# Layer 2's attention: probabilities stay unnormalised, and the gate is multiplied by transposed reciprocal sums, two tiles at a time

## The chip, the cores and the metric

One core of a Trainium2 chip runs the whole program in one launch. The metric is the device time of an execution in microseconds. Of the kernel before, three runs and one profiled execution are at hand. PE is TensorE, DVE is VectorE, ACT is ScalarE, POOL is GpSimd and SP is the queue that issues the transfers.

## What is computed

The reference is a stack of three layers over 512 tokens of width 1024 (and, in the first, 256 context tokens): windowed attention with sinks (A below), multi-head latent attention (B), and a block that joins neighbourhood attention and an mLSTM (C and D). The change lies in B alone, which for each block of 128 queries computes

```
s = (einsum('bqhd,bkhd->bhqk', qn_b, kn_all)
     + einsum('bqhr,bkr->bhqk', qr_b, kr_all)) * scale      # 16 heads, 768 keys
p = softmax(s, axis=-1)
o = einsum('bhqk,bkhd->bqhd', p, v_all)
y = (o * silu(g)) @ w_o
x = x + gate * y
```

The softmax divides each row of exponentials by its sum. That sum belongs to a query and a head, so the division may be made on the probabilities, on the output `o`, or on the gate `silu(g)` that `o` is multiplied by.

## The kernel before

The layers run one after the other on all engines; every engine has its own list of instructions, written out in program order, and they meet through semaphores. Nothing reorders them: what waits on an engine holds up all that is written behind it.

Attention is worked through in **tiles** `m`. A tile is 128 queries of one pair of heads, so it holds two **units** `n = 2m` and `n = 2m+1`, one per head. Layer B has 8 pairs of heads and 4 tiles for each, 32 tiles and 64 units (`A_END` to `B_END`). For each unit:

- PE makes the scores (`scores`, products at L658): 3 products of 256 columns against the context keys and 3 of 512 against the other keys. They land in one of two double banks.
- DVE takes the row maximum (L1999) and turns it into the bias of the exponential (L2000), both in `negmax`.
- ACT makes the exponentials (`exps`, L1267) from PSUM into SBUF, and with them the row sum in `STAT[:, 2]`.
- DVE normalises (`normalise`): the reciprocal of the sum (L1981), then all 768 columns of the unit times it (L1982), which signals `probs_ready`.
- PE transposes the probabilities in six blocks of 128x128 (`turn`, L779) into banks 4 and 5. It waits for `probs_ready` and for `turned_read`, which says that ACT has taken the unit before out of these banks.
- ACT copies the turned block to SBUF (`turned`, L1276) and signals `turned_read`.
- PE multiplies values and turned probabilities for both units of a tile (`weigh_values`, L791: 12 products, of which the profile records 24) into bank 6, columns by tile, rows by head. After the fourth tile of a pair DVE multiplies bank 6 by the gate in `OG` (`gate_output`, L1989).

`attend` on PE writes, for tile m: scores of 2m, turn of 2(m-1), scores of 2m+1, turn of 2(m-1)+1, the values of tile m-2, and then a **filler**, a projection for the next pair of heads (L675): 6 products of 512 columns in the first of the four tiles, 3 of 512 in the second, 3 of 256 in the third, none in the fourth. ACT takes a filler out of its bank (L1433), DVE makes the low part of it (L2158).

On DVE `attend` writes for tile m: the gate of tile m-3 if it ends a pair, negmax of 2m, the low part of a filler, negmax of 2m+1, and the two normalisations of tile m.

Behind the last tile the output projection of B starts (L675 again). Its right-hand side is the gated output, split by ACT (L1297) into a high part and by DVE (L2178) into a low part; the first product of each k waits for both.

Of the kernel before, what the change touches and what calls it, by code (L numbers as in the profile page):

```python
# [7 lines left out]
P = 128  # L8
# [24 lines left out]
ALU = mybir.AluOpType  # L33
# [255 lines left out]
def build(nc, wstream, cst, rope, cols, x_in, ctx_in, vbias, rpb_band, rows_dram, out):  # L289
# [15 lines left out]
    with es:  # L305
# [97 lines left out]
        QRAWB, COSB, KRF = PPT[:, 2560:3072], PPT[:, 3072:3584], PPT[:, 3584:4352]  # L403
        CKR, SQCK, RSK = LOC_[:, 0:768], LOC_[:, 768:1536], LOC_[:, 1536:2304]
        OB = [tiles(R1, KD, S), tiles(R1[:, KD * S:], KD, S)]
        def ada_buffer(layer, b):

            return LOC_[:, 5376:5888]
# [57 lines left out]
        def each_token(ap):  # L466
# [15 lines left out]
        kr_high = sem("rope_keys_high")  # L482
        kr_split, kr_in, qb_in = sem("rope_keys_split"), [sem("rope_keys_in0"), sem("rope_keys_in1")], [
            sem("rope_queries_in0"), sem("rope_queries_in1")]
        qr_hi, qr_lo = sem("roped_query_high"), sem("roped_query_low")
        cos_done, rope_sum = sem("cos_done"), sem("rope_sum")
        kz_done, q_lo = sem("keys_split", ), sem("q_low")
# [100 lines left out]

        def is_c(n):
            return n >= 2 * B_END  # L590

        def score_bank(n):

# [46 lines left out]
        def _(pe):  # L640
# [123 lines left out]
            def scores(n):  # L764
# [5 lines left out]
                    mm = sum_of(score_bank(n)[:, c0:c0 + width], products)  # L770
                mm.then_inc(s_ready, 1)

            def turn(n):
                u = units[n]
                pe.wait_ge(p_ready, n + 1)
                if n >= 1:
                    pe.wait_ge(pt_read, n - 1 if is_c(n) else n)
                for i in range(len(u["values"])):
                    mm = pe.transpose(turned_bank(n)[:, i * P:i * P + P], probs(n)[:, i * P:i * P + P], ident)  # L779
                mm.then_inc(pt_ready, 1)  # L780
# [15 lines left out]
            def attend(m0, m1, pair_ready, fillers, behind=1, values_first=False, drained=True):  # L796
                before = list(opened)

                def banks_read(first, *banks):
                    for b in banks if first else ():  # L800
                        last = max((tasks[n][1] for n in before if tasks[n][0] == b), default=0)
                        if last:
                            pe.wait_ge(acc_read[b], last)

                for m in range(m0, m1 + behind + 1):
                    if m < m1:
                        if units[2 * m]["pair_first"]:
                            pair_ready(units[2 * m]["pair"])
                        banks_read(m == m0, 0, 1)
                        scores(2 * m)  # L810
                    if m0 <= m - behind < m1:
                        banks_read(m - behind == m0, 4, 5, 6)
                        turn(2 * (m - behind))
                    ahead = values_first or m == m1
                    if ahead and m0 <= m - behind - 1 < m1:
                        weigh_values(m - behind - 1)
                    if m < m1:
                        banks_read(m == m0, 2, 3)
                        scores(2 * m + 1)
                    if m0 <= m - behind < m1:  # L820
                        turn(2 * (m - behind) + 1)
                    if not ahead and m0 <= m - behind - 1 < m1:
                        weigh_values(m - behind - 1)
                    if m < m1 or values_first:
                        for name in fillers(m):
                            make(name)

                pe.wait_ge(exp_done, 2 * m1)
                pe.wait_ge(pt_read, 2 * m1)
                if drained:  # L830
                    pe.wait_ge(o_read, group_of[m1 - 1] + 1)
# [284 lines left out]
        def _(act):  # L1116
# [154 lines left out]
            def turned(n):  # L1271
                m, w = n // 2, P * len(units[n]["values"])
                act.wait_ge(pt_ready, n + 1)
                if m >= 2:
                    act.wait_ge(pv_done, m - 1)
                act.activation(turned_probs(m, n % 2)[:, 0:w], turned_bank(n)[:, 0:w], ACT.Copy).then_inc(pt_read, 1)  # L1276

            def attend(m0, m1, evacs, feeds=None):

# [473 lines left out]
        def _(dve):  # L1753
# [220 lines left out]
            def normalise(n):  # L1974
# [4 lines left out]
                if u["sink"] is not None:  # L1979
# [2 lines left out]
                dve.tensor_scalar(probs(n)[:, 0:w], probs(n)[:, 0:w], STAT[:, 4, i:i + 1], None,  # L1982
                                  ALU.mult).then_inc(p_ready, 1)

            def gate_output(m):

                u = units[2 * m]
# [4 lines left out]
            def attend(m0, m1, others, later=None):  # L1992
# [13 lines left out]

                early = m0 == 0
                for m in range(m0, m1 + 2):
                    if not early and m0 <= m - 3 and units[2 * (m - 3)]["out"] is not None:
                        gate_output(m - 3)  # L2010
                    if m < m1:
                        negmax(2 * m)
                    if m0 < m <= m1:
                        others(m - 1)
                    if m < m1:
                        negmax(2 * m + 1)
                        normalise(2 * m)
                    if early and m0 <= m - 2 < m1 - 1 and units[2 * (m - 2)]["out"] is not None:
                        gate_output(m - 2)
                    if m < m1:  # L2020
                        normalise(2 * m + 1)
                    if later and m0 < m <= m1:
                        later(m - 1)
                gate_output(m1 - 1)

            def others_a(m):
# [997 lines left out]
```

## Time and profile before

| | us |
|---|---|
| median of 3 runs | 1164.02 |
| the runs | 1162.57 to 1164.15 |
| profiled execution, span from first to last instruction | 1164.7 |
| PE busy | 1102.9 (95%) |
| DVE busy | 726.2 (62%) |
| ACT busy | 652.1 (56%) |
| POOL busy | 416.5 (36%) |

The profiled execution is given by its span alone; it is 0.7 us above the median of the runs. Durations of PE's products overlap (they are pipelined), so a product's own duration is longer than the time after which the next one starts. In the timeline below, the first number of a row is the start and the second the time from that start to the end of the last instruction of the row, in microseconds; `xN` is how many instructions were merged, and the square bracket is idle time of that engine before them with what ended it.

### The profile page before, as it was taken

The numbers are of one execution on the slowest core, as the hardware profiler recorded it, in microseconds if no ns is written. First come the engines' busy times: TensorE is split into PE (matmuls) and PEld (weight loads), VectorE is DVE, ScalarE is ACT, GpSimd is POOL, SyncE is SP. The second block draws the span as 40 slices with busy tenths as digits, with TensorE's granted clock in tenths as the row PEclk, the third lists the DMA queues.
The fourth block names the chain that finished last, engine by engine and source line by source line (L and its number), as shares of the span: only waits on it lengthen the run. The fifth ranks groups of instructions, "written<-read, shape, count | busy, mean of one in ns | idle before, by whom it ended". The sixth has DMA issues, their size and how long they took to land.

```text
span 1164.7 us, 20187 instructions
## 1 busy us (share of the span) xinstructions
PE 1102.9 (95%) x7408; PEld 899.2 (77%) x7408; DVE 726.2 (62%) x1584; ACT 652.1 (56%) x1363; POOL 416.5 (36%) x513
## 2 busy tenths in 40 slices
PE   4899999999998899999999999999999999999996
PEld 0587787878886589888688887798878777888785
DVE  5475665766668725463688788745766775427745
ACT  4614455545556525653577777846567753457733
POOL 1643112111220243676400001416653335456781
PEclk9899999999999999999999999999999999999999
DMA  8732343513113631131201101052312404213112
GB/s 353 270 144 64 111 171 104 187 64 145 46 28 122 228 105 37 37 108 38 57 10 37 64 10 36 13 164 72 87 37 87 150 19 127 91 55 117 47 37 73
DMA packets 34253, 109.33 MB, mean 94 GB/s; under 512 B 4516, under 2 KB 7076, under 8 KB 33772
## 3 DMA queue, kind: packets, MB, share of 16 engines
q1 hardware_dynamic: 34156, 108.05, 27.6%
q8 instruction: 60, 0.98, 0.3%
q14 instruction: 37, 0.30, 0.1%
HBM read 101.39 MB, written 2.11 MB: 89 GB/s over the span
## 4 chain that ended last, share of the span: by engine, by line
PE 77%; DVE 10%; ACT 5%; issue 3%; POOL 3%; DMA 2%; SPq 0%; POOLq 0%; DVEq 0%; ACTq 0%
PE PS L675 31%; PE PS L658 15%; PE PS L791 8%; PE PS L779 7%; PE PS L975 6%; PE PS L1043 3%; PE PS L710 2%; DMA AF<-wstream 2%; PE PS L876 1%; PE PS L691 1%; DVE AD L2364 1%; ACT AF L1267 1%; POOL AR L2545 1%; DVE AF L1982 1%; POOL AR L2561 1%
## 5 line engine op out<-in xcount | busy, mean ns | idle before, releaser
L2545 POOL TENSOR_TENSOR AR<-AF,AR 128x256 fp32r<-128x256 f32 x396 | 301.7, 797 | 596.3 <-ACT AR L1144 596.3
L675 PE MATMUL PS<-AR 128*128 128x512 f32 (+1 forms) x2208 | 450.4, 360 | 4.7 <-POOL AR L2545 1.4
L675 PEld LDWEIGHTS PS<-AR 128*128 128x128 f32 x2208 | 364.0, 189 | 71.8 <-issue 9.7
L658 PE MATMUL PS<-AR 128*128 128x256 f32 (+4 forms) x1284 | 245.5, 327 | 6.7 <-ACT AF L1267 1.7
L658 PEld LDWEIGHTS PS<-AR 128*128 128x128 f32 (+1 forms) x1284 | 180.3, 190 | 42.1 <-issue 21.7
L1276 ACT ACTIVATE AF<-PS 128x512 f32<-128x512 f32 (+3 forms) x192 | 124.6, 649 | 101.1 <-PE PS L779 97.0
L1267 ACT ACTIVATE AF<-PS,AF 128x512 f32<-128x512 f32 (+3 forms) x192 | 140.8, 734 | 27.1 <-DVE AF L2341 18.3
L779 PE MATMUL PS<-AF 128*128 128x128 f32 x864 | 127.7, 275 | 8.3 <-DVE AF L1982 5.7
L1144 ACT ACTIVATE AR<-AF 128x1024 fp32r<-128x1024 f32 x99 | 103.4, 1052 | 41.4 <-PE PS L975 27.9
L779 PEld LDWEIGHTS PS<-AF 128*128 128x128 f32 x864 | 100.2, 140 | 32.6 <-issue 15.5
L791 PE MATMUL PS<-AF 128*64 128x128 f32 x1728 | 115.8, 279 | 3.1 <-DVE AF L1989 2.2
L2003 DVE CUSTOM_DVE_ANT_0 PS<-PS,AF 128x512 f32<-128x512 f32 (+2 forms) x96 | 68.6, 714 | 74.5 <-PE PS L658 73.2
L1982 DVE TENSOR_SCALAR AF<-AF 128x512 f32<-128x512 f32 (+3 forms) x192 | 104.8, 546 | 6.9
L791 PEld LDWEIGHTS PS<-AF 128*64 128x64 f32 x1728 | 92.8, 137 | 19.7 <-issue 15.8
L1999 DVE TENSOR_REDUCE AF<-PS 128x1 f32<-128x768 f32 x64 | 61.2, 956 | 17.9 <-PE PS L658 15.9
L975 PE MATMUL PS<-AR 128*128 128x512 f32 x288 | 66.7, 392 | 0.2 <-issue 0.2
L975 PEld LDWEIGHTS PS<-AR 128*128 128x128 f32 x288 | 53.8, 188 | 12.1 <-issue 1.0
L710 PE MATMUL PS<-AF 128*12 128x512 f32 x288 | 45.3, 644 | 17.8 <-DMA AF<-wstream 14.7
L2561 POOL TENSOR_TENSOR AR<-AF,AR 128x256 fp32r<-128x256 f32 (+2 forms) x40 | 44.3, 1114 | 25.2 <-ACT AF L1187 24.6
L2061 DVE SCALAR_TENSOR_TENSOR AF<-PS,AF 128x256 f32<-128x256 f32 (+1 forms) x48 | 25.3, 527 | 38.2 <-PE PS L1043 19.3
L2572 POOL TENSOR_TENSOR AF<-AF 128x512 f32<-128x512 f32 x15 | 19.5, 1302 | 74.2 <-ACT AF L1223 73.2
L1043 PE MATMUL PS<-AR 128*128 128x512 f32 x168 | 39.9, 393 | 2.0 <-POOL AR L2656 1.1
(213 smaller groups left out, 1136.4 us busy)
## 6 DMA issues: line engine op xcount, KB each, us to landing
AF<-wstream SPq DMA_DIRECT2D x171, 512.0 KB, 5.1
AF<-x_in SPq DMA_DIRECT2D x2, 1024.0 KB, 8.9
AD<-rows SPq DMA_DIRECT2D x4, 512.0 KB, 5.8
out<-AF SPq DMA_DIRECT2D x16, 128.0 KB, 1.9
AF<-AF SPq DMA_DIRECT2D x28, 64.0 KB, 2.0
AF<-rpb_band SPq DMA_DIRECT2D x8, 224.0 KB, 4.9
BIAS<-rpb_band SPq DMA_DIRECT2D x8, 224.0 KB, 4.7
AF<-ctx_in SPq DMA_DIRECT2D x1, 1024.0 KB, 5.8
```

The source lines that it names most:

```text
L658: mm = pe.matmul(out, stationary, moving, start=i == 0, stop=i == len(products) - 1)
L675: mm = pe.matmul(out[:, 0:t1 - t0], a, b, start=k == 0 and i == 0, stop=k == nk - 1 and i == 2)
L779: mm = pe.transpose(turned_bank(n)[:, i * P:i * P + P], probs(n)[:, i * P:i * P + P], ident)
L791: mm = pe.matmul(bank[6][64 * h:64 * h + 64, u["o0"]:u["o0"] + P], u["values"][i], turned_probs(m, h)[:, i * P:i * P + P], start=i == 0, s ...
L975: mm = pe.matmul(out, a, b, start=c == order[0] and r == 0 and i == 0, stop=c == order[-1] and r == 1 and i == 2)
L1043: mm = pe.matmul(out, a, b, start=k == 0 and i == 0, stop=k == KD - 2 and i == 2)
L1144: act.activation(weight(name)[:, 0, :], raw(c), ACT.Copy).then_inc(hi_done, 1)
L1267: act.activation(probs(n)[:, 0:u["c1"] - u["c0"]], score_bank(n)[:, u["c0"]:u["c1"]], ACT.Exp, bias=STAT[:, 1, i:i + 1], scale=-1.0 if is_ ...
L1276: act.activation(turned_probs(m, n % 2)[:, 0:w], turned_bank(n)[:, 0:w], ACT.Copy).then_inc(pt_read, 1)
L1982: dve.tensor_scalar(probs(n)[:, 0:w], probs(n)[:, 0:w], STAT[:, 4, i:i + 1], None, ALU.mult).then_inc(p_ready, 1)
L2003: ins = dve.tensor_tensor_reduce(s, s, u["bias"], -SCALE_A, NSINK[:, h:h + 1], ALU.add, ALU.min, STAT[:, 1, i:i + 1])
L2545: ins = pool.tensor_tensor(w[:, 1, at:at + 256], raw(c)[:, at:at + 256], w[:, 0, at:at + 256].bitcast(F32), ALU.subtract)
```

## The change

In layer B the two normalisations of a tile are gone: PE turns the exponentials as they are, as soon as ACT has made them (`exp_done` in place of `probs_ready`). Instead:

- `invert(m)` on DVE takes the reciprocals of the two sums of a tile and spreads each over 64 columns, a block of 128x128 in a ring of four (`INV`). It is written behind negmax of 2(m+1)+1.
- `turn_sums(i)` on PE transposes two such blocks, of tiles i and i+1, into the 256 columns of banks 4 and 5 that the probabilities leave free (`INV_T`). Now the rows are the two heads' 64 channels each and the columns the queries, as in the gate. It is written into the turn of unit 2(i+2)+1, ahead of that unit's own six transposes; the last pair is turned behind the last unit's.
- ACT copies these 256 columns to SBUF (`INV_ROWS`) behind the copy of the unit itself, and only then signals `turned_read`. It does so for 15 of the 16 pairs of tiles.
- `scale_gate(j)` on DVE multiplies 256 columns of the gate in `OG` by them, at the head of its tile 4+2j, ahead of `gate_output`. The last one reads PSUM directly, between the low parts of the output's first half and the last `gate_output`.

Layers A and C keep their normalisation.

```diff
+        INV, INV_ROWS = tiles(ROPE[:, 1, :], 4, P), tiles(ROPE[:, 0, :], 2, 2 * P)
+        INV_T = PTP[:, 768:1024]
...
+        def late(n):
+            return 2 * A_END <= n < 2 * B_END
+        def probs_made(n):
+            if late(n):
+                return exp_done, n + 1
+            return p_ready, n + 1 - (2 * (B_END - A_END) if is_c(n) else 0)
+        def sums_turned_with(n):
+            i = n // 2 - A_END
+            return late(n) and n % 2 == 1 and i % 2 == 0 and i >= 2
...
+            def turn_sums(i):
+                for at in range(2):
+                    pe.wait_ge(inv_ready, i + at + 1)
+                    mm = pe.transpose(INV_T[:, at * P:at * P + P], INV[:, (i + at) % 4], ident)
+                return mm
...
-                pe.wait_ge(p_ready, n + 1)
+                pe.wait_ge(*probs_made(n))
...
+                if sums_turned_with(n):
+                    turn_sums(n // 2 - A_END - 2)
...
+                    if late(2 * m0) and m == m1:
+                        pe.wait_ge(pt_read, 2 * m1)
+                        turn_sums(m1 - A_END - 2).then_inc(inv_turned, 1)
...
-                act.activation(turned_probs(m, n % 2)[:, 0:w], turned_bank(n)[:, 0:w], ACT.Copy).then_inc(pt_read, 1)
+                ins = act.activation(turned_probs(m, n % 2)[:, 0:w], turned_bank(n)[:, 0:w], ACT.Copy)
+                if sums_turned_with(n):
+                    j = (m - A_END) // 2 - 1
+                    if j >= 2:
+                        act.wait_ge(inv_read, j - 1)
+                    ins = act.activation(INV_ROWS[:, j % 2], INV_T, ACT.Copy)
+                ins.then_inc(pt_read, 1)
...
+            def invert(m):
+                i, n = m - A_END, 2 * m % 4
+                dve.wait_ge(exp_done, 2 * m + 2)
+                if i >= 4:
+                    dve.wait_ge(pt_ready, 2 * (A_END + (i - 4) // 2 * 2 + 2) + 2)
+                signal(dve.reciprocal(tiles(INV[:, i % 4], 2, 64), STAT[:, 2, n:n + 2].unsqueeze(2).to_broadcast([P, 2, 64])),
+                       inv_ready, i + 1)
+            def scale_gate(j, rows):
+                gate = OG[:, j // 2, 2 * P * (j % 2):2 * P * (j % 2) + 2 * P]
+                signal(dve.tensor_tensor(gate, gate, rows, ALU.mult), inv_read, j + 1)
...
+                    if not early and (m - m0) % 2 == 0 and m - m0 >= 4:
+                        dve.wait_ge(pt_read, 2 * (m - 2) + 2)
+                        scale_gate((m - m0 - 4) // 2, INV_ROWS[:, (m - m0 - 4) // 2 % 2])
...
+                    if early and m < m1:
                         normalise(2 * m)
+                    if not early and m0 <= m - 1 < m1:
+                        invert(m - 1)
...
+                if not early:
+                    dve.wait_ge(inv_turned, 1)
+                    scale_gate((m1 - m0) // 2 - 1, INV_T)
                 gate_output(m1 - 1)
```

What moves on PE, first of the kernel before, at a tile of layer B whose filler is 3 products of 512 columns (L658 scores, L779 turn, L791 values, L675 filler):

```order
L779 MATMUL PS<-AF 128x128 x6
L658 MATMUL PS<-AR 128x256 x3
L658 MATMUL PS<-AR 128x512 x3
L779 MATMUL PS<-AF 128x128 x6
L791 MATMUL PS<-AF 64x128 x12
L675 MATMUL PS<-AR 128x512 x3
```

and in the changed kernel, where the same lines are L805, L675, L817 and L692, and L794 is `turn_sums`:

```order
L805 MATMUL PS<-AF 128x128 x6
L675 MATMUL PS<-AR 128x256 x3
L675 MATMUL PS<-AR 128x512 x3
L794 MATMUL PS<-AF 128x128 x2
L805 MATMUL PS<-AF 128x128 x6
L817 MATMUL PS<-AF 64x128 x12
L692 MATMUL PS<-AR 128x512 x3
```

Two transposes stand ahead of the odd unit's six. This is in every second tile, 15 times; the rest of PE's list is as it was, but for two more behind the last unit.

On DVE one tile of layer B with a gated output at its head, before (L1981 and L1982 normalise, L1989 gates, L1999 and L2000 are negmax, L2158 a filler's low part):

```order
L1981 RECIPROCAL AF<-AF 128x1
L1982 TENSOR_SCALAR AF<-AF 128x768
L1981 RECIPROCAL AF<-AF 128x1
L1982 TENSOR_SCALAR AF<-AF 128x768
L1989 SCALAR_TENSOR_TENSOR AF<-PS,AF 128x512
L1999 TENSOR_REDUCE AF<-PS 128x1
L2000 TENSOR_SCALAR AF<-AF 128x1
L2158 TENSOR_TENSOR AR<-PS,AR 64x512 x2
```

and in the changed kernel (L2026 is `invert`, L2032 `scale_gate`, L2038 the gate, L2048 and L2049 negmax, L2216 the low part):

```order
L2026 RECIPROCAL AF<-AF 128x128
L2032 TENSOR_TENSOR AF<-AF 128x256
L2038 SCALAR_TENSOR_TENSOR AF<-PS,AF 128x512
L2048 TENSOR_REDUCE AF<-PS 128x1
L2049 TENSOR_SCALAR AF<-AF 128x1
L2216 TENSOR_TENSOR AR<-PS,AR 64x512 x2
```

The four instructions of two normalisations have become one reciprocal for the tile before, and every second tile has a scaling of the gate at its head. At the end of the layer DVE has the low parts of the first half of the output, the last scaling, the last gate, and the rest of the low parts:

```order
L2236 TENSOR_TENSOR AR<-AF,AR 128x256 x7
L2032 TENSOR_TENSOR AF<-AF,PS 128x256
L2038 SCALAR_TENSOR_TENSOR AF<-PS,AF 128x512
L2236 TENSOR_TENSOR AR<-AF,AR 128x256
L2246 TENSOR_TENSOR AF<-AF 128x8
L2236 TENSOR_TENSOR AR<-AF,AR 128x256 x8
```

where before the gate (L1989) stood directly behind the seven low parts (L2178).

## Rows read from the trace of the kernel before

**Rows 1.** The page, span and busy time of each engine.

```profile
span 1164.7 us, 20187 instructions
PE 1102.9 (95%) x7408; PEld 899.2 (77%) x7408; DVE 726.2 (62%) x1584; ACT 652.1 (56%) x1363; POOL 416.5 (36%) x513
```

**Rows 2.** Stretches of layer B's attention, busy time and count by engine.

```profile
core 0: us, PE busy (x) PEld busy (x) DVE busy (x) ACT busy (x) POOL busy (x), PEclk, DMA share, GB/s
660.00:750.00 90.00, 89.07 (x793) 73.75 (x789) 70.85 (x150) 69.30 (x119) 17.79 (x26) 1.00 0.13 39
```

**Rows 3.** Groups by form, 571 to 756 us: busy, mean ns | idle before.

```profile
L779 PE MATMUL PS<-AF 128*128 128x128 f32 x384 | 53.4, 275 | 2.4 <-ACT AF L1276 1.3 <-DVE AF L1982 1.1
...
L1982 DVE TENSOR_SCALAR AF<-AF 128x768 f32<-128x768 f32 x64 | 41.2, 644 | 2.3
...
L1981 DVE RECIPROCAL AF<-AF 128x1 f32<-128x1 f32 x64 | 10.1, 158 | 13.3 <-ACT AF L1267 13.3
...
L1433 ACT ACTIVATE AR<-PS 64x256 fp32r<-64x256 f32 x14 | 5.2, 374 | 0.4 <-PE PS L675 0.3
```

**Rows 4.** Waits, 571 to 756 us: total, times, longest.

```profile
PE PS L779 <- ACT AF L1276: 1.3, 3, 0.5
PE PS L779 <- DVE AF L1982: 1.1, 1, 1.1
```

**Rows 5.** Timeline of a tile in the middle of layer B.

```profile
645.50 0.82 PE L779 MATMUL PS<-AF 128*128 128x128 f32 x6
...
646.36 0.81 ACT L1276 ACTIVATE AF<-PS 128x768 f32<-128x768 f32 x1 [0.46 <-PE PS L779]
...
647.31 0.85 PE L779 MATMUL PS<-AF 128*128 128x128 f32 x6
...
648.09 1.53 PE L791 MATMUL PS<-AF 128*64 128x128 f32 x24
648.20 0.81 ACT L1276 ACTIVATE AF<-PS 128x768 f32<-128x768 f32 x1
...
649.38 0.91 ACT L1267 ACTIVATE AF<-PS,AF 128x768 f32<-128x768 f32 x1 [0.37 <-DVE AF L2000]
649.45 0.62 DVE L1982 TENSOR_SCALAR AF<-AF 128x768 f32<-128x768 f32 x1
...
651.40 0.82 PE L779 MATMUL PS<-AF 128*128 128x128 f32 x6
```

**Rows 6.** Timeline, the first tiles of layer B.

```profile
574.03 1.98 DVE L1982 TENSOR_SCALAR AF<-AF 128x768 f32<-128x768 f32 x1
...
576.27 0.85 PE L779 MATMUL PS<-AF 128*128 128x128 f32 x6 [1.10 <-DVE AF L1982]
...
579.14 0.96 DVE L1999 TENSOR_REDUCE AF<-PS 128x1 f32<-128x768 f32 x1
...
581.21 1.18 ACT L1433 ACTIVATE AR<-PS 64x512 fp32r<-64x512 f32 x2
...
583.38 0.84 PE L779 MATMUL PS<-AF 128*128 128x128 f32 x6 [0.37 <-ACT AF L1276]
```

**Rows 7.** Timeline, a late turn in layer B.

```profile
717.67 0.85 PE L779 MATMUL PS<-AF 128*128 128x128 f32 x6 [0.46 <-ACT AF L1276]
```

**Rows 8.** Timeline, end of layer B's attention.

```profile
756.86 1.53 PE L791 MATMUL PS<-AF 128*64 128x128 f32 x24 [0.90 <-ACT AF L1276]
757.14 1.77 DVE L2178 TENSOR_TENSOR AR<-AF,AR 128x256 fp32r<-128x256 f32 x5 [2.47 <-ACT AR L1297]
758.32 13.93 PE L675 MATMUL PS<-AR 128*128 128x256 f32 x114
758.82 0.68 DVE L1989 SCALAR_TENSOR_TENSOR AF<-PS,AF 128x512 f32<-128x512 f32 x1
...
760.06 0.43 DVE L2178 TENSOR_TENSOR AR<-AF,AR 128x256 fp32r<-128x256 f32 x1 [0.55 <-ACT AR L1297]
...
760.60 2.77 DVE L2178 TENSOR_TENSOR AR<-AF,AR 128x256 fp32r<-128x256 f32 x8
```

More of the change, by code:

```diff
@@ L484, in build @@
             sem("rope_queries_in0"), sem("rope_queries_in1")]
+        inv_ready, inv_turned, inv_read = sem("inverse_sums"), sem("last_inverse_sums_turned"), sem("inverse_sums_read")
         qr_hi, qr_lo = sem("roped_query_high"), sem("roped_query_low")
@@ L2016, in attend @@
                         negmax(2 * m + 1)
+                    if early and m < m1:
                         normalise(2 * m)
+                    if not early and m0 <= m - 1 < m1:
+                        invert(m - 1)
                     if early and m0 <= m - 2 < m1 - 1 and units[2 * (m - 2)]["out"] is not None:
                         gate_output(m - 2)
-                    if m < m1:
+                    if early and m < m1:
                         normalise(2 * m + 1)
```

## The prediction

> **What bounds the kernel now.** The page comes first [rows 1]: PE is busy for 95% of the span, DVE for 62%, ACT for 56%. So an edit that takes work from DVE pays only where PE waits for DVE, and one that gives PE work costs that work unless PE was waiting there. That has to be read in layer B itself. In 90 us from its middle [rows 2] PE is busy for 89.07 us at a granted clock of 1.00; DVE has 16 us of slack and ACT 21. The reader should see an engine that is full, beside two that keep up.
>
> Busy time counts overlapping products, so I check it in the timeline [rows 5]. Even units turn without any wait. Odd units (647.31) start just after ACT has copied the even unit out of the same banks: the copy ran from 646.36 to 647.17. DVE is nowhere in that. And the next even unit, normalised by 650.07 (649.45 plus 0.62), is turned at 651.40, 1.3 us later. The waits of the whole layer say the same [rows 4]: PE's turns waited for the normalisation once, 1.1 us, and for ACT's copies three times, 1.3 us. That is all the removed work can give back directly.
>
> **What goes from DVE.** 64 reciprocals of 158 ns and 64 scalings of 644 ns, 51.3 us busy [rows 3]. In the steady tiles they are hidden by PE, so I cost them at nothing; they only leave room. The cover isn't lost, since PE gets longer, not shorter.
>
> **What goes from the path: the start of the layer.** The first normalisation took 1.98 us instead of 0.62 (574.03 to 576.01), and PE turned the first unit at 576.27 after 1.10 us of waiting for it [rows 6]. With the exponentials as the only condition it turns at about 575.2: 1.1 us earlier. The wait that comes next is at 583.38, 0.37 us for an ACT copy that came behind ACT's filler copy (581.21 to 582.39). That filler copy stands behind the fourth unit's exponential, and this behind its row maximum, now at 579.14. Free of the scalings, DVE starts the third unit's maximum when its scores are there, at 575.2; with 1.1 us for it and its bias and 1.4 us for the filler's low part the fourth comes at about 577.8, 1.3 us earlier. So the lateness stays and all around it moves by 1.3. I take **-1.3 us**. Bounds: 1.1 us, if only the first wait goes, and 1.7 us, if the late copy's 0.37 goes too.
>
> **What comes to PE.** 15 pairs of transposes inside the stage and one pair at its end. One transpose has a duration of 275 ns [rows 3], but six of them take 0.82 us [rows 5], so a further one costs (0.82 - 0.275) / 5 = 0.109 us. The new ones stand between the scores and the unit's own transposes, the same kind before and behind, so I use that spacing: 30 x 0.109 = **+3.3 us**. They stand behind the wait for ACT's copy, so they can't fill what PE waits there (the turn at 647.31 starts 0.14 us after the copy's end, which bounds it). Bounds: nothing less than 3.3 unless that wait hides some of it, which the order forbids; and if each pair also breaks the stream once, as the change from transposes to value products does (0.78 us from 647.31 to 648.09, where six spacings would be 0.68, thus 0.1 us), 15 x 0.1 = 1.5 more.
>
> The Trainium skill (TensorE: Matmul & The Clock Gate, Part 4: PE-mode transpose) puts a transpose within a kernel at about 275 ns. By that the new ones would be an estimated 8.8 us in place of 3.5.
>
> **What comes to ACT.** 15 copies of 256 columns out of PSUM, 0.374 us each by a copy of that width [rows 3], 5.6 us on an engine with a fifth of its time free. Each stands ahead of `turned_read` of an odd unit. PE's next turn comes after the values (1.53 us), a filler or none, and scores: from 648.09 to 651.40, against a copy that would end at 649.4 in place of 649.01. Nobody waits. Behind it on ACT is the exponential of the odd unit, which waited 0.37 us for DVE anyway (649.38) [rows 5]: it starts when it did. So nothing; at most, if the whole of it were passed on to the next turn, 15 x 0.37 = 5.6 us.
>
> **What comes to DVE.** 32 reciprocals of 128 columns and 16 scalings of 256. A scaling is near the 256-column low parts (0.43 us for one) [rows 8]. For the reciprocal the trace has only one column at 158 ns. Its lower end is about 0.3 us, at the rate of a column per nanosecond at which the 512 columns of the gate take 0.68 us [rows 8]; I have no row for the upper end. What decides is room: per tile two normalisations of 0.8 us go, so up to 1.6 us for the reciprocal DVE is no later at the next negmax than now. I cost it at nothing.
>
> **The end of the layer.** Now the last copy is followed by the values (756.86), the output projection (758.32) without a gap in 13.93 us, the gate at 758.82, its high and low part by 760.49, and the other half's low parts from 760.60, one each 0.35 us [rows 8]. The two last transposes are in front of the values: 0.11 us for one and, as after every transpose, 0.2 us to the first value product: +0.3 us. On DVE the last scaling waits for these transposes, at about 757.2, but is written behind the seven low parts, which end at 758.9; so the gate moves by the scaling's length, 0.43 to 0.5 us, and with it both kinds of low part. PE needs the eighth k of the first half at 758.32 + 21 x 0.12 = 760.85, moved to 761.15; it gets its low part at 760.49 + 0.45 = 760.94. The second half is tighter: first needed 0.36 us after that, 761.5, and there at about 761.45. So a stall of 0 to 0.3 us, of which I take 0.1. End: **+0.4 us**, between 0.3 and 0.7.
>
> **Sum:** -1.3 + 3.3 + 0.4 = **+2.4 us**, on a profiled span of 1164.7; all bounds together (ACT's and the division's upper ends are rivals below) -1.7 + 3.3 + 0.3 = +1.9 to -1.1 + 4.8 + 0.7 = +4.4. The chain behind it is PE without a gap for tens of microseconds, and the layers after it hang on PE's results, so the shift should arrive at the end in full. The median of the runs, 1164.02, lies 0.7 below the span; I add the shift to the median: **1166.4 us**, slower by 0.2%. And 0.2%, 2.3 us, is about what a measurement of this kernel can tell from no change, so the forecast sits on that line.
>
> **Rivals.**
> 1. *DVE's relief speeds up every tile; not slower.* If the up to 0.14 us before each odd turn were due to DVE's chain and not to ACT's copy, it would go 31 times (4.3 us), and with it the late turns such as the one at 717.67, 0.46 us [rows 7], of which the layer has up to three (1.3 us for ACT [rows 4]). Then -1.3 - 4.3 - 1.3 + 3.3 + 0.4 = -3.2 at most: 1160.8 us. For it: ACT's exponential does wait for DVE at 649.38. Against it: the turn at 647.31 follows ACT's copy closely and even turns come over a microsecond after DVE's part, and the late turn is put down to ACT [rows 7], behind a filler copy that waits for PE. It decides if ACT's copy of an even unit starts earlier against PE's last transpose than it does now, 0.04 us behind its end. Chance 0.08, half of it beyond 0.2%.
> 2. *ACT becomes late.* The 0.37 us are passed on: up to +5.6, thus 1172.0, or half of it, 1169.2. For it: ACT is close behind PE in each turn. Against: the idle 0.37 us at 649.38. Chance 0.09.
> 3. *Each new transpose costs its duration*, 32 x 0.275 = 8.8 in place of 3.5 us: 1171.7. For it: the duration in the row. Against: six in 0.82 us. The Trainium skill's page named above is on this side; the trace isn't. Chance 0.04.
> 4. *The division is dear*, so that DVE's negmax comes late: each 0.1 us over the 1.6 us of room costs 32 x 0.1 = 3.2 us, thus 1169.6 at 1.7 us. No row bears on it beyond the 158 ns of one column. Chance 0.03.
>
> **How the numbers follow.** The forecast's own case has 0.76; its range of +1.9 to +4.4 has its weight at the lower end, since rows of six transposes show no breaks, and the medians scatter by some 0.5 us (the three runs by 1.6), so the 2.3 us line halves it, 0.38 slower and 0.38 within. Slower: 0.38 + 0.16 from rivals 2 to 4 = 0.54. Within 0.2%: 0.38 + 0.04 = 0.42. Faster: 0.04. The range 1164.2 to 1169.0 holds the forecast's case with the scatter (1165.9 to 1168.4 and somewhat more) and half of rival 2; it leaves out rivals 1, 3 and most of 4.
>
> **What the new profile would show.** Right: DVE busy less by over 20 us; pairs of transposes with the next six 0.22 us later than now; the first turn of the layer at about 575.2; the output projection at 758.3 + 2.4 = 760.5 or a little over, so attention longer by 2.0 to 2.4 us from 571.5 on; PE without new waits in the middle. Wrong: a turn of an even unit that waits for ACT (rival 2), odd turns closer behind the scores than 0.33 us (rival 1), new transposes 0.2 us or more apart (rival 3), reciprocals over 1.6 us (rival 4), or a stage that grows by 2.4 us and a total that doesn't.

## The result and the profile after

The changed kernel took 1166.41 us (median of 8 runs, 1165.29 to 1169.62) against 1163.36 us (8 runs, 1162.57 to 1164.31) for the kernel before on the same chip: ratio 1.0023, 95% interval 1.0013 to 1.0033. Repeated later it gave 1165.05 us (11 runs), ratio 1.0012, interval 1.0002 to 1.0023. So the two comparisons make it slower by 2.7 and 1.4 us, with intervals that reach from 0.2 to 3.8 us. The profiled execution, at 1169.62 us, is the slowest of the eight; its span is 1.8 us less than that time, as in every run here.

The page, which answers to [rows 1]:

```profile
span 1167.8 us, 20262 instructions
PE 1107.6 (95%) x7440; PEld 905.3 (78%) x7440; DVE 714.7 (61%) x1504; ACT 655.0 (56%) x1378; POOL 415.7 (36%) x513
```

PE gained 4.7 us of busy time, and DVE lost only 11.5. The groups by form of 571 to 758 us tell why DVE lost so little (busy, mean ns | idle before):

```profile
L2026 DVE RECIPROCAL AF<-AF 128x128 f32<-128x128 f32 x32 | 30.5, 952 | 0.4 <-ACT AF L1296 0.4
...
L2032 DVE TENSOR_TENSOR AF<-AF 128x256 f32<-128x256 f32 x15 | 6.4, 425 | 0.7
L794 PE MATMUL PS<-AF 128*128 128x128 f32 x30 | 6.1, 286 | 0.4 <-issue 0.4
...
L1310 ACT ACTIVATE AF<-PS 128x256 f32<-128x256 f32 x15 | 5.7, 377 | 0.0
```

A reciprocal of 128 columns takes 952 ns where one column took 158 [rows 3], so 30.5 us of reciprocals and 6.4 of scalings came for the 51.3 that went. (That would leave 14 us less; the durations in the groups overlap a little, the page counts overlaps once.) The waits of the same stretch (total, times, longest) show that PE does not wait for the reciprocals:

```profile
DVE AF L2048 <- PE PS L675: 44.8, 42, 2.9
...
PE PS L805 <- ACT AF L1305: 0.9, 2, 0.5
```

DVE's row maximum waits 44.8 us for PE's scores, and PE's turns wait for ACT 0.9 us in two places where it was 1.3 in three [rows 4]. The missing one is the late turn of [rows 7]. It is still there; it now begins with the new transposes, and its 0.40 us are put down to "issue". A timeline row:

```profile
719.81 0.41 PE L794 MATMUL PS<-AF 128*128 128x128 f32 x2 [0.40 <-issue]
```

**The start of the layer**, in the timeline (start, time to the end; compare [rows 6]). One row of the kernel before that [rows 6] don't have:

```profile
579.16 0.98 PE L675 MATMUL PS<-AR 128*128 128x512 f32 x3 [0.21 <-DVE AR L2158]
```

and the changed kernel:

```profile
573.23 1.29 PE L675 MATMUL PS<-AR 96*128 96x256 f32 x6 [0.75 <-issue]
...
576.77 0.82 PE L805 MATMUL PS<-AF 128*128 128x128 f32 x6
...
579.49 0.98 PE L692 MATMUL PS<-AR 128*128 128x512 f32 x3
...
583.70 0.84 PE L805 MATMUL PS<-AF 128*128 128x128 f32 x6 [0.48 <-ACT AF L1305]
```

The first row is the second unit's scores, which in the kernel before began at 571.46. The first turn has lost its 1.10 us of waiting. So has the filler at 579.16, which waited another 0.21 us for DVE's low part: behind the scalings DVE was late with that too, and now it isn't. The late fourth turn keeps its wait. From the second unit's scores to the first turn it was 576.27 - 571.46 = 4.81 us and is 3.54, thus 1.27 less; from them to the fourth turn it was 583.38 - 571.46 = 11.92 us and is 583.70 - 573.23 = 10.47: **-1.45 us**.

**A tile with new transposes**, in the timeline:

```profile
588.03 1.30 PE L675 MATMUL PS<-AR 96*128 96x256 f32 x6
588.31 0.81 ACT L1305 ACTIVATE AF<-PS 128x768 f32<-128x768 f32 x1 [0.94 <-PE PS L805]
...
589.22 0.41 PE L794 MATMUL PS<-AF 128*128 128x128 f32 x2
...
589.47 0.82 PE L805 MATMUL PS<-AF 128*128 128x128 f32 x6
...
590.22 1.53 PE L817 MATMUL PS<-AF 128*64 128x128 f32 x24
```

ACT's copy ends at 589.12 and PE begins 0.10 us later. In the kernel before it began 0.14 us after that copy's end (647.17 to 647.31, [rows 5]). The unit's own six transposes follow 0.25 us behind the first new one. So the pair adds less than 0.22 us; what follows is taken up by the experiments.

**The end of the layer**, in the timeline (compare [rows 8]):

```profile
757.96 0.88 PE L805 MATMUL PS<-AF 128*128 128x128 f32 x6
...
759.74 0.44 PE L794 MATMUL PS<-AF 128*128 128x128 f32 x2 [0.90 <-ACT AF L1305]
...
760.10 1.53 PE L817 MATMUL PS<-AF 128*64 128x128 f32 x24
...
761.70 0.42 DVE L2032 TENSOR_TENSOR AF<-AF,PS 128x256 f32<-128x256 f32 x1
762.15 0.69 DVE L2038 SCALAR_TENSOR_TENSOR AF<-PS,AF 128x512 f32<-128x512 f32 x1
...
763.40 0.43 DVE L2236 TENSOR_TENSOR AR<-AF,AR 128x256 fp32r<-128x256 f32 x1 [0.55 <-ACT AR L1332]
```

and, in the timeline of PE alone,

```profile
761.57 29.08 PE L692 MATMUL PS<-AR 128*128 128x256 f32 x240
```

From the last turn to the output projection it was 758.32 - 755.08 = 3.24 us and is 761.57 - 757.96 = 3.61: **+0.37 us**, all of it in the 0.36 us between the two new transposes and the values. The output projection then runs without a gap: the later gate and low parts are still in time.

**Outside the change.** From the second unit's scores to the output projection it took 186.86 us and takes 188.34: +1.48. What is behind it went from 406.41 to 406.26. But the whole layer also begins 1.77 us later (573.23 for 571.46), ahead of all that was changed. The windows of busy time there, before and then after (PEclk is the granted clock as a share of 2.4 GHz):

```profile
324.00:336.00 12.00, 10.32 (x67) 8.16 (x64) 8.95 (x26) 6.58 (x19) 2.84 (x4) 0.86 0.15 46
399.00:406.00 7.00, 5.98 (x39) 4.46 (x40) 4.48 (x10) 3.65 (x9) 3.48 (x4) 1.00 0.34 99
```

```profile
324.00:336.00 12.00, 10.17 (x51) 7.83 (x49) 7.94 (x25) 5.67 (x17) 2.83 (x4) 0.72 0.14 46
399.00:406.00 7.00, 5.83 (x30) 3.97 (x30) 3.93 (x11) 2.35 (x6) 3.46 (x4) 0.76 0.34 94
```

In the second window the granted clock fell from 1.00 to 0.76: 0.24 x 7 us / 0.5 = 3.4 us at the lower level (1.2 GHz) that were not there before, and in the first 0.14 x 12 / 0.5 = 3.4 us more. Whether that belongs to the change had to be settled first.

### The profile page after: what moved, and what is told of

Its sections match the earlier page's. It is cut to its first block, busy times and chain, and to the rows that moved or that the text cites. A ratio compares the mean times of both kernels' runs of the same rounds, so it can differ in the third digit from the quotient of the medians.

```text
span 1167.8 us, 20262 instructions
## 1 busy us (share of the span) xinstructions
PE 1107.6 (95%) x7440; PEld 905.3 (78%) x7440; DVE 714.7 (61%) x1504; ACT 655.0 (56%) x1378; POOL 415.7 (36%) x513
## 4 chain that ended last, share of the span: by engine, by line
PE 75%; DVE 12%; ACT 5%; issue 4%; POOL 3%; DMA 1%; SPq 0%; DVEq 0%; POOLq 0%; ACTq 0%
PE PS L692 30%; PE PS L675 15%; PE PS L817 8%; PE PS L805 7%; PE PS L1004 6%; PE PS L1072 3%; PE PS L727 2%; PE PS L905 1%; PE PS L708 1%; ACT AF L1296 1%; DVE AD L2422 1%; DVE AF L2119 1%; POOL AR L2603 1%; POOL AR L2619 1%; ACT AR L1578 1%
## 5 line engine op out<-in xcount | busy, mean ns | idle before, releaser
L692 PE MATMUL PS<-AR 128*128 128x512 f32 (+1 forms) x2208 | 453.6, 362 | 4.5 <-POOL AR L2603 1.4
L692 PEld LDWEIGHTS PS<-AR 128*128 128x128 f32 x2208 | 366.3, 190 | 72.3 <-issue 9.7
L675 PE MATMUL PS<-AR 128*128 128x256 f32 (+4 forms) x1284 | 245.5, 327 | 6.7 <-ACT AF L1296 1.7
L675 PEld LDWEIGHTS PS<-AR 128*128 128x128 f32 (+1 forms) x1284 | 180.0, 190 | 42.1 <-issue 20.8
L805 PE MATMUL PS<-AF 128*128 128x128 f32 x864 | 127.4, 274 | 7.0 <-DVE AF L2017 4.7
L805 PEld LDWEIGHTS PS<-AF 128*128 128x128 f32 x864 | 101.2, 140 | 25.9 <-DVE AF L2017 8.5
L817 PE MATMUL PS<-AF 128*64 128x128 f32 x1728 | 115.8, 279 | 2.3 <-DVE AF L2038 2.3
L817 PEld LDWEIGHTS PS<-AF 128*64 128x64 f32 x1728 | 92.8, 137 | 19.0 <-issue 16.2
L2048 DVE TENSOR_REDUCE AF<-PS 128x1 f32<-128x768 f32 x64 | 61.3, 958 | 46.3 <-PE PS L675 44.8
L2017 DVE TENSOR_SCALAR AF<-AF 128x512 f32<-128x512 f32 (+2 forms) x128 | 63.6, 497 | 4.6
```

The lines of the kernel that those rows point to most:

```text
L675: mm = pe.matmul(out, stationary, moving, start=i == 0, stop=i == len(products) - 1)
L692: mm = pe.matmul(out[:, 0:t1 - t0], a, b, start=k == 0 and i == 0, stop=k == nk - 1 and i == 2)
L817: mm = pe.matmul(bank[6][64 * h:64 * h + 64, u["o0"]:u["o0"] + P], u["values"][i], turned_probs(m, h)[:, i * P:i * P + P], start=i == 0, s ...
```

## The experiments

For all of them "the stage" is the time from the layer's first score product to the first product of the output projection (2.04 us more than from the second unit's scores), and "the rest" what comes after, each compared with the kernel before (188.90 and 406.41 us). "Sum" is thus what a kernel's own change costs by its trace, without the part ahead of layer B; "timed" is the ratio of the runs.

| kernel | stage | rest | sum, us | timed ratio and interval | runs |
|---|---|---|---|---|---|
| the change | 190.38 | 406.26 | +1.33 | 1.0023 (1.0013 to 1.0033) | 8 |
| after_again | 190.40 | 406.22 | +1.31 | 1.0012 (1.0002 to 1.0023) | 11 |
| no_sums | 187.41 | 406.27 | -1.63 | 0.9993 (0.9983 to 1.0002) | 12 |
| sums_added | 192.50 | 406.54 | +3.73 | 1.0036 (1.0023 to 1.005) | 5 |
| first_pair | 187.65 | 406.23 | -1.43 | 0.9995 (0.9985 to 1.0004) | 11 |
| third_wait | 187.50 | 406.25 | -1.56 | 0.9989 (0.9979 to 0.9999) | 12 |
| with_scores | 189.02 | 406.36 | +0.07 | 1.0002 (0.999 to 1.0013) | 12 |
| sums_twice | 193.72 | 406.33 | +4.74 | 1.004 (1.0027 to 1.0054) | 6 |
| first_pair_wait | 186.36 | 406.28 | -2.67 | 0.9974 (0.9965 to 0.9984) | 12 |
| odd_width | 189.00 | 405.99 | -0.32 | 1.0007 (0.9998 to 1.0017) | 11 |
| two_source | 188.16 | 406.36 | -0.79 | 0.9994 (0.9985 to 1.0004) | 11 |
| after_wait | 189.71 | 406.25 | +0.65 | 1.0013 (1.0004 to 1.0022) | 11 |
| wait_all | 186.33 | 406.21 | -2.77 | 0.9979 (0.997 to 0.9988) | 11 |

The kernel before had medians of 1164.07, 1164.16 and 1164.53 us (29, 29 and 33 runs) beside these. Sum and timed ratio tell the same story within about 1.4 us, which is what the part ahead of the layer leaves open.

**The change once more** (after_again, no edit).

> The changed kernel once more, unaltered. Theory S (the stage): layer B's attention, from its first score to the first product of the output projection, takes 188.3 us in place of 186.9, and nothing else of the program changes, so the times differ by 1.3 to 1.5 us once runs with the same number of half-clock stretches are set side by side; the other 1.7 us of the first profile are one more such stretch ahead of layer B (at 402 us) and a longer one at 327. Theory P (the program): those stretches come with the changed program in every run, and the times differ by about 3 us (ratio 1.0026) again, with a lower granted clock in its runs. Both: attention 188.2 to 188.4 us.

The stage repeats to 0.02 us (190.40), and the layer's first score product starts at 566.62 us, where it was 569.42 before and 571.19 in the first profile after. Of the stretches at the lower clock between 320 and 410 us this execution has none. Over all the traces that start lies between 566.3 and 571.2 us, whatever the kernel. So the 1.77 us ahead of the layer are no property of the changed program, and the idea that it brings such stretches with it falls. Stretches at the lower clock go with a later start, roughly: in the eight traces with none to 10.2 us of them ahead of the layer it starts at 566.3 to 567.2 us, in the six with 13.7 to 20.5 us at 567.8 to 571.2. They are not all of it: from the 89th to the 93rd unit's scores, at about 377 to 390 us, where no trace has such a stretch, the kernel before took 0.7 to 1.3 us longer than each of the other thirteen executions, and nothing here says why.

**Without the sums' way** (no_sums). It leaves out the softmax division: the reciprocals, their transposes, copies and scalings are gone.

```diff
-                if sums_turned_with(n):
-                    turn_sums(n // 2 - A_END - 2)
...
-                        turn_sums(m1 - A_END - 2).then_inc(inv_turned, 1)
...
-                    ins = act.activation(INV_ROWS[:, j % 2], INV_T, ACT.Copy)
...
-                        scale_gate((m - m0 - 4) // 2, INV_ROWS[:, (m - m0 - 4) // 2 % 2])
...
-                        invert(m - 1)
...
-                    scale_gate((m1 - m0) // 2 - 1, INV_T)
```

> Leaves out the division of layer B's softmax: no normalisation, and no reciprocals, transposes, copies and scalings of the gate either. Theory S: only the gain at the start of the layer is left; attention takes 186.9 - 1.45 = 185.4 us, ratio 0.9988. Rival (DVE's relief speeds every tile): attention 184 us or less, the odd turns closer than 0.32 us behind the last score. Rival (ACT was late because of the copies): late turns of 0.5 us vanish; by theory S the two or three beside ACT's weight copies stay.

The stage is 1.49 us shorter than before, which is the gain at its start (1.44 us by the fourth turn) and next to nothing else: free of 51.3 us of normalisation, DVE sped up no later tile. The odd turns still come 1.24 us behind the scores and 0.14 behind ACT's copy, all 31 of them, and the late turns stay. Against the change it is 190.38 - 187.41 = 2.97 us shorter: the price of all that was added.

**The additions alone** (sums_added): the kernel before, with its normalisation, and two transposes of the identity where the change has its own, and ACT's copies of them.

```diff
+            def turn_sums():
+                for at in range(2):
+                    mm = pe.transpose(INV_T[:, at * P:at * P + P], ident, ident)
...
+                if sums_turned_with(n):
+                    turn_sums()
...
+                        turn_sums()
...
+                    ins = act.activation(INV_ROWS[:, (m - A_END) // 2 % 2], INV_T, ACT.Copy)
```

> The kernel before, with 32 transposes (of the identity matrix) and 15 copies of 256 columns in the places where the changed kernel has them; normalisation stays on DVE. Theory S, by the changed kernel's trace: 0.17 us for a pair in the stage and 0.3 at its end, 15 x 0.17 + 0.3 = 2.9 us: attention 189.8 us, ratio 1.0025. The prediction's spacing of 0.109: 3.6 us, attention 190.4, ratio 1.0031. Duration of a transpose as its price: 8.8 us, attention 195.7.

It costs the stage 3.60 us, more than expected and more than the 2.97 that the change pays for the same work, and just what the prediction's working gives for transposes (3.3 + 0.3 = 3.6). The difference is in its timeline:

```profile
597.34 0.81 ACT L1296 ACTIVATE AF<-PS 128x768 f32<-128x768 f32 x1 [0.46 <-PE PS L796]
...
598.30 0.41 PE L786 MATMUL PS<-AF 128*128 128x128 f32 x2
...
598.54 0.82 PE L796 MATMUL PS<-AF 128*128 128x128 f32 x6
```

Here PE starts 0.15 us after the copy's end (598.15), as in the kernel before, and not 0.10. What differs is the list of waits: the change's transposes wait for one semaphore more, that of the reciprocals.

**Only the first two tiles unnormalised** (first_pair): the start's gain with one pair of transposes in place of sixteen.

```diff
-            return 2 * A_END <= n < 2 * B_END
+            return 2 * A_END <= n < 2 * (A_END + 2)
...
-            return late(n) and n % 2 == 1 and i % 2 == 0 and i >= 2
+            return n % 2 == 1 and i == 2
...
```

> Only the first two tiles of layer B stay unnormalised, and one pair of blocks is turned; all other tiles are normalised as before. Theory S: it keeps the gain at the start (1.45 us) and pays one pair (0.2 us): attention 185.6 us, ratio 0.9989 against the kernel before. Rival (the gain is spread over the layer): attention 186.7 or more, ratio 1.000.

Stage -1.25 us, which is -1.45 and one pair at 0.2. So the gain is all in the first two tiles, and the other 30 only paid.

**A third wait alone** (third_wait): the kernel before, whose odd turns in layer B also wait for a semaphore that has been up since the start.

```diff
+                if 2 * A_END <= n < 2 * B_END and n % 2 == 1:
+                    pe.wait_ge(consts_ready, 1)
```

> The kernel before, with one more semaphore wait, long fulfilled, ahead of each odd unit's turn in layer B. Theory W: the 0.05 us by which a new pair came cheaper in the changed kernel (first new transpose 0.279 us behind the last score's start, where odd turns have 0.324) is the form of the wait: with two semaphores beside the first weight load's own, PE's queue goes on 0.05 us sooner after ACT's copy. Then 31 odd turns give up to 1.5 us: attention 187.4 us in place of 188.9 (counted from the first score's start), ratio 0.9987. Rival D: it came from DVE having less to do; then an added wait gives nothing: 188.9 us or more, ratio 1.000.

A wait more, and the stage is 1.40 us shorter. Its timeline:

```profile
599.58 1.30 PE L658 MATMUL PS<-AR 96*128 96x256 f32 x6
599.86 0.81 ACT L1278 ACTIVATE AF<-PS 128x768 f32<-128x768 f32 x1 [0.46 <-PE PS L781]
...
600.77 0.85 PE L781 MATMUL PS<-AF 128*128 128x128 f32 x6
```

PE turns 0.10 us after the copy's end (600.67). In the records of PE's queue the kernel before has, ahead of such a turn, a semaphore instruction that waits for one semaphore (`turned_read`). It appears only 38 ns after the copy's end, lasts 51 ns, and the weight load starts 25 ns behind it. Where the turn has three waits, that instruction holds two; it has stood there for some 2 us already, ends 43 ns after the copy's end, and the load again starts 25 ns behind it. So the saving lies between the copy's end and the end of the semaphore instruction, 89 ns in the one form and 43 in the other. 31 odd turns by 0.045 us make the 1.40.

**The sums behind the scores' bank** (with_scores): the two transposes are made ahead of the odd unit's scores, in columns of their bank that the scores leave free, so that they lie in front of the wait for the copy and not behind it. ACT copies them behind that unit's exponential.

```diff
+                if sums_turned_with(n):
+                    turn_sums(n // 2 - A_END - 3, score_bank(n)[:, 0:2 * P])
                 for c0, width, products in u["segments"]:
...
```

> The changed kernel, with 15 of the 16 pairs of transposes written ahead of the next odd unit's scores, into columns of the score bank that layer B leaves free; ACT copies them behind that unit's exponential. They then stand ahead of the wait for ACT's copy and fill it. Theory S: a pair costs 0.218 us less the wait of 0.095 us, so 15 x 0.12 = 1.8 us and 0.3 at the end on top of the 187.4 us without sums: 189.6 us, 0.8 less than the changed kernel's 190.4. Rival: the later scores delay row maximum, exponential and the next turn: 190.4 us or more.

The timeline of such a tile:

```profile
594.61 0.82 PE L805 MATMUL PS<-AF 128*128 128x128 f32 x6
...
595.26 0.38 PE L785 MATMUL PS<-AF 128*128 128x128 f32 x2
...
595.40 1.30 PE L675 MATMUL PS<-AR 96*128 96x256 f32 x6
595.47 0.81 ACT L1311 ACTIVATE AF<-PS 128x768 f32<-128x768 f32 x1 [0.46 <-PE PS L805]
...
596.54 0.82 PE L805 MATMUL PS<-AF 128*128 128x128 f32 x6
...
597.29 0.85 PEld L817 LDWEIGHTS PS<-AF 128*64 128x64 f32 x15 [0.17 <-issue]
```

The odd turn now comes 1.14 us behind the scores and 0.26 after the copy's end (596.28): it no longer waits for ACT. From the even turn to the values it is 597.29 - 594.61 = 2.68 us, against 2.58 in no_sums, so a pair costs 0.10 us here. The wait ahead of each odd turn can be filled, by work that stands in front of it.

**The transposes twice** (sums_twice), which prices them by themselves.

```diff
                     turn_sums(n // 2 - A_END - 2)
+                    turn_sums(n // 2 - A_END - 2)
```

> The changed kernel with each of the 15 pairs of transposes in the stage made twice, one after the other. Theory S: the second pair stands behind the wait and costs the plain spacing, 15 x 0.218 = 3.3 us: attention 193.7 us in place of 190.4. Rival (each break costs extra): 194.5 or more. Duration as price: 15 x 2 x 0.275 = 8.3 us, 198.7.

The stage is 193.72 - 190.38 = 3.34 us longer for 30 transposes: 0.111 us each. In its timeline:

```profile
599.08 0.63 PE L794 MATMUL PS<-AF 128*128 128x128 f32 x4
...
599.54 0.82 PE L806 MATMUL PS<-AF 128*128 128x128 f32 x6
```

Four in 0.46 us. A duration of 286 ns in the groups is no price.

**Both gains together** (first_pair_wait): first_pair with the third wait of third_wait (the same two lines).

> Only the first two tiles unnormalised, and the additional wait ahead of each odd turn of layer B. Theory S with W: 187.65 us of attention less 30 x 0.05: 186.2 us, ratio 0.9977 against the kernel before. Rival D: 187.65 us, ratio 0.9989.

The stage is 1.29 us shorter than first_pair's and 2.54 shorter than the kernel before's. At 1161.45 us against 1164.16 (29 runs) it is faster than the kernel before: 0.9974, interval 0.9965 to 0.9984. The changed kernel was slower than that one in both of its comparisons.

**Is the first scaling held by the port?** In the kernel before it took 1.98 us while POOL worked (four of L2545, 572.77 to 575.59), and 0.62 without. The two experiments change that scaling alone. odd_width makes 767 columns and then one:

```diff
+                if n == 2 * A_END:
+                    dve.tensor_scalar(probs(n)[:, 0:w - 1], probs(n)[:, 0:w - 1], STAT[:, 4, i:i + 1], None, ALU.mult)
+                    dve.tensor_scalar(probs(n)[:, w - 1:w], probs(n)[:, w - 1:w], STAT[:, 4, i:i + 1], None,
+                                      ALU.mult).then_inc(p_ready, 1)
+                    return
```

> The kernel before, with the very first scaling of layer B (1.98 us in its trace, 0.62 elsewhere) made as two instructions of 767 columns and of 1. Theory L: the 1.98 us are DVE waiting for POOL, as the Trainium skill has it (SBUF - State Buffer) for the two engines' shared port, which an even width at double rate needs and an odd width at single rate doesn't; then the 767 columns take about 0.9 us, the first turn comes 1.1 us sooner, and attention is 187.6 to 187.8 us in place of 188.9, ratio 0.999. Rival: DVE is slow there for another reason (its first reading of the exponentials, say); then it takes 2 us again, and attention stays at 188.9.

two_source multiplies by a second tensor, the reciprocal spread over the columns:

```diff
+                if n == 2 * A_END:
+                    dve.tensor_tensor(probs(n)[:, 0:w], probs(n)[:, 0:w], STAT[:, 4, i:i + 1].to_broadcast([P, w]),
+                                      ALU.mult).then_inc(p_ready, 1)
+                    return
```

> The same first scaling as a product of two tensors, the second the reciprocal broadcast over 768 columns. Theory L: two inputs from SBUF need the shared port too, so it still takes about 2 us and attention stays near 188.9. Rival (only the double rate is what waits): 0.9 us, attention 187.7.

The timeline of odd_width, then of two_source:

```profile
570.52 2.82 POOL L2550 TENSOR_TENSOR AR<-AF,AR 128x256 fp32r<-128x256 f32 x4
...
571.80 1.95 DVE L1983 TENSOR_SCALAR AF<-AF 128x767 f32<-128x767 f32 x1
...
574.13 0.84 PE L779 MATMUL PS<-AF 128*128 128x128 f32 x6 [1.17 <-DVE AF L1984]
```

```profile
570.02 3.85 POOL L2549 TENSOR_TENSOR AR<-AF,AR 128x256 fp32r<-128x256 f32 x4
...
571.30 0.97 DVE L1983 TENSOR_TENSOR AF<-AF 128x768 f32<-128x768 f32 x1
...
572.53 0.85 PE L779 MATMUL PS<-AF 128*128 128x128 f32 x6
...
575.70 0.97 PE L675 MATMUL PS<-AR 128*128 128x512 f32 x3 [0.48 <-DVE AR L2162]
```

The odd width changed nothing: 1.95 us, and again the scaling ended 0.41 us after POOL's four (573.34). With the second tensor DVE was through in 0.97 us, PE's wait was gone, and POOL's four took 3.85 us in place of 2.82. POOL's third, during that scaling, took 1.44 us where it was 0.74, and its fourth 1.05, beside the second unit's ordinary scaling, which took 0.82 in place of 0.62. The two engines do hold each other up here, and which of them waits changed with the form of the instruction: both forms began 0.56 to 0.58 us into POOL's second instruction. The Trainium skill (SBUF — State Buffer, Who interferes with whom) has a port pair that DVE and GpSimd take in turn for a whole instruction, DVE in its two-port modes or with two inputs in SBUF. That the two engines hold each other up in both forms agrees with the traces: 1.98 us in place of 0.62 for DVE, 3.85 in place of 2.82 for POOL. My expectation that 767 columns would be free of it missed; the runs don't tell which condition of the form decides that. For two_source I had expected 2 us again, which missed too. The rival's 0.9 us came, but the stage lost only 188.90 - 188.16 = 0.74 us of the 1.2 that it promised: the filler of the second tile now waits 0.48 us for DVE's low part, where it was 0.21. So the first scaling alone is about half of the start's 1.45 us; the rest needs DVE free of the next scalings as well.

**The third wait at the other odd turns of the change** (after_wait), **and at all turns of first_pair_wait, of layers A and C too** (wait_all):

```diff
+                if 2 * A_END <= n < 2 * B_END and n % 2 == 1 and not sums_turned_with(n):
+                    pe.wait_ge(consts_ready, 1)
```

```diff
-                if 2 * A_END <= n < 2 * B_END and n % 2 == 1:
-                    pe.wait_ge(consts_ready, 1)
+                pe.wait_ge(consts_ready, 1)
```

> The changed kernel, with the additional fulfilled wait ahead of the 16 odd turns of layer B that have no new transposes. Theory W: 16 x 0.05 = 0.8 us less: attention 189.6 us in place of 190.4. Rival: the 0.05 us belong to the new transposes themselves, 190.4.

> As first_pair_wait (ratio 0.9974), with the additional wait ahead of every turn in layers A, B and C. Theory W: layer A has some 20 turns whose first transpose comes 0.175 us behind the last score in place of 0.12, so up to 20 x 0.05 = 1.0 us more: the stretch ahead of layer B shrinks by 0.5 to 1.0 us, attention stays at 186.4, ratio 0.9967. Rival: the wait costs where nothing was being waited for; layer B's even turns then add up to 31 x 0.05 = 1.5 us and attention is over 187.

after_wait has the stage at 189.71: 0.67 us less for 16 turns, 0.04 each, as in third_wait. Its timed ratio, 1.0013, doesn't stand apart from the change's own. wait_all gained nothing on first_pair_wait (stage 186.33, ratio 0.9979): at layer B's even turns, which don't wait for ACT, the added wait neither gains nor costs. The 0.5 to 1.0 us that I expected in layer A didn't come either: from its first scores to those of the 65th unit wait_all takes 200.35 us and first_pair_wait 200.45.

## Why the prediction held, and where it was off

The total was forecast at 1166.4 us and measured at 1166.41, but that closeness is luck. The sum behind it, +2.4 us, was too high by about one, and its lower bound, +1.9, too: the traces give the change +1.3 us. The rest of the first comparison's 3 us comes from ahead of layer B, by scatter. The repeat's +1.4 is nearer to what the change costs.

- *The start*: forecast -1.3 us, bounds 1.1 and 1.7; measured -1.45. The first wait went, and the late fourth turn moved with all around it (0.48 us of waiting, once 0.37), as forecast. Its own terms give more than it took: 575.2 + 1.1 + 1.4 = 577.7 and not 577.8, thus 1.44 us. And it named the wait at 583.38 as the next one behind the first, where PE's filler at 579.16 had waited 0.21 us for DVE; that went too.
- *30 transposes at 0.109 us, +3.3*: **this is the step that was off.** The stage less its two ends gives 1.48 + 1.45 - 0.37 = 2.56 us, 0.17 a pair. The spacing itself was right: 0.111 in sums_twice, and 3.60 in sums_added for all sixteen pairs. Wrong was "nothing less than 3.3 unless that wait hides some of it, which the order forbids". The order does forbid it, but the wait got 0.045 us shorter, since the new semaphore changed its form: 15 by 0.045 is the missing 0.7 us. The possible break of 0.1 us a pair didn't show.
- *The end*: forecast +0.4, measured +0.37. But the 0.1 us of stall in it wasn't there, and the two transposes cost 0.36 rather than 0.3.
- *ACT*: 15 copies of 377 ns, and no turn waited for them. Rival 2 is out.
- *DVE*: 952 ns a reciprocal, inside the 1.6 us of room; rival 4 is out. The sign I gave for it, busy less by over 20 us, failed (11.5), as it took the low end of 0.3 us for granted.
- *Rival 1*, DVE's relief: no_sums has the relief without the additions and gains 1.49 us, all but 0.05 at the start, where the rival wanted 4.3 and 1.3 more.
- *Rival 3*, the duration as price: 0.111 us against 0.275. The Trainium skill's 275 ns (TensorE: Matmul & The Clock Gate, Part 4: PE-mode transpose) is a duration, and the groups agree with it (286 ns); as a price for one more in a row the runs refute it.
- *The signs in the profile*: the first turn comes 3.54 us behind the second unit's scores (forecast 575.2 - 571.5 = 3.7); attention grew by 1.48, not 2.0 to 2.4.
- *The rest*: the shift did arrive in full; what comes behind the stage differs by 0.15 us. It only wasn't all that arrived. And odd turns closer behind the scores than 0.33 us, the sign of rival 1, did show: the 15 with new transposes come at 0.28. But they are the ones with the new form of wait; in no_sums, where DVE has all its relief and the form is the old one, no odd turn comes closer to the copy than 0.14 us.

## What to carry to other kernels

Where one engine is full, taking 51 us of work from another gave back only the start of the layer, where the full engine had waited for it, 1.45 us, and that could be had by changing two tiles (first_pair) without paying for the other thirty. Price an instruction in a row by how far it moves its neighbours, and look at the form of the wait as well as at its releaser. Before a difference of 2 or 3 us in 1164 is explained, see in the trace whether it lies in the stage that was edited.

## What the runs showed of the hardware that was not expected

- PE starts 0.14 to 0.15 us after the end of the ACT copy that it waits for when the semaphore instruction ahead of the turn holds one semaphore, and 0.10 us when it holds two: 1.40 us over 31 turns. The semaphore instruction ends 89 ns after the copy in the one form and 43 ns in the other. Why the second semaphore helps stays open.
- A DVE reciprocal costs (952 - 158) / 127 = 6.3 ns for each further column of 128 lanes, where a scaling of 256 columns takes 0.43 us in all.
- DVE and POOL held each other up: a scaling of 0.62 us took 1.98 us, and ended about 0.4 us after POOL's group; a product of two tensors in its place took 0.97 us, and POOL's group 1.03 us more.
- The time at which layer B starts spreads over 5 us from execution to execution, and the executions differ in how many of PE's stretches at 1.2 GHz, near 30, 54, 326 and 402 us, they have (none to five ahead of the layer); before-and-after traces of one execution each don't resolve the total to better than that.
